# Moving the sink exponential two steps down ScalarE's queue in a windowed-attention stage

## The diff under test

ScalarE's list in `pairs` gets another order. The exponential of the sink, which stood directly behind the exponential of the tile's last head, comes two steps later, behind `high_p` of the step. Nothing else is changed.

```diff
                 act.wait_ge(es_d, START + t + 1)
                 nc.scalar.activation(es[j], es[j], ACT.Exp).then_inc(es_e, 1)
-            pairs(act, ((exponent, 0), (exp_sink, 0), (high_p, -1)))
+            pairs(act, ((exponent, 0), (high_p, -1), (exp_sink, -2)))
```

## The computation

```python
s_band = jnp.where(mask[None, :, None, None], s_band, NEG_INF)
s_ctx = jnp.einsum('bnqhgd,bchd->bnhgqc', qb, kc).astype(jnp.float32) * ATTN_SCALE
s_sink = jnp.broadcast_to(sink..., s_band.shape[:-1] + (1,))
p = jax.nn.softmax(jnp.concatenate([s_band, s_ctx, s_sink], -1), axis=-1)
o = einsum(p_band, vb) + einsum(p_ctx, vc)
```

## The kernel as it stood

| | |
|---|---|
| median of 3 runs | 2356.53 us (2355.9 to 2357.95) |
| profiled execution, its own time | 2356.53 us |
| its span, first to last instruction | 2354.7 us |
| attention stage in the span | about 739 to 983 us |
| mean granted TensorE clock over the span | 0.893 |

### Profiler output for the unedited kernel

The page is one execution under the profiler, slowest core; times in us unless marked ns, Lnnn a source line. Parts: engine busy times, 40 slices in busy tenths (PEclk is TensorE's granted clock), DMA queues, the critical chain, the costliest instruction groups (busy, mean ns, idle before and its releaser), DMA issues. The chain is left out here.

```text
span 2354.7 us, 41853 instructions
## 1 busy us (share of the span) xinstructions
PE 1865.1 (79%) x12124; PEld 1089.5 (46%) x12125; DVE 1536.9 (65%) x1840; ACT 982.0 (42%) x1254; POOL 425.9 (18%) x383
## 2 busy tenths in 40 slices
PE   6869999965333999699997189999999889999920
PEld 1147767742112777555554044545444444445410
DVE  1264544447787999766775852666677898765538
ACT  2022223218553888722221041444556666554312
POOL 0000000000000222121221221222323333222217
PEclk9979999987666999898887589999999999999965
DMA  9621111010114111223332363888699999976636
GB/s 357 217 80 41 67 36 45 28 41 0 57 54 167 60 61 59 69 93 121 107 122 86 117 232 64 274 276 272 225 322 301 375 374 375 357 267 198 184 99 232
DMA packets 162351, 383.51 MB, mean 163 GB/s; under 512 B 17620, under 2 KB 30324, under 8 KB 161268
## 3 DMA queue, kind: packets, MB, share of 16 engines
q1 hardware_dynamic: 145160, 320.40, 37.2%
q0 software_dynamic: 14832, 54.01, 9.5%
q10 hardware_dynamic: 2304, 8.39, 1.0%
HBM read 313.51 MB, written 69.26 MB: 163 GB/s over the span
## 5 line engine op out<-in xcount | busy, mean ns | idle before, releaser
L1876 PE MATMUL ps<-arena 128*128 x1200 | 459.0, 383 | 45.7 <-DVE arena L1796 45.6
L1796 DVE SCALAR_TENSOR_TENSOR arena<-arena 128x2048 f32 (+1 forms) x186 | 421.1, 2288 | 107.0 <-ACT arena L1740 51.3
L1877 PE MATMUL ps<-arena 128*128 x1200 | 458.3, 382 | 0.0
L1878 PE MATMUL ps<-arena 128*128 x1200 | 457.9, 382 | 0.0
L555 PE MATMUL ps<-arena 128*128 128x256 f16 (+1 forms) x2448 | 325.3, 295 | 21.5 <-DVE arena L466 21.5
L1734 ACT ACTIVATE arena<-arena 128x2048 f32 (+1 forms) x124 | 233.3, 1908 | 148.6 <-DMA arena<-w 64.0
L555 PEld LDWEIGHTS ps<-arena 128*128 128x128 f16 x2448 | 242.2, 100 | 99.0 <-issue 15.5
L1876 PEld LDWEIGHTS ps<-arena 128*128 128x128 f16 x1200 | 118.0, 98 | 186.5 <-issue 60.4
L1878 PEld LDWEIGHTS ps<-arena 128*128 128x128 f16 x1200 | 118.2, 99 | 140.9 <-issue 4.2
L1877 PEld LDWEIGHTS ps<-arena 128*128 128x128 f16 x1200 | 118.0, 98 | 131.6 <-issue 3.3
L820 PE MATMUL ps<-arena 128*128 128x512 f32 (+1 forms) x160 | 76.5, 643 | 108.6 <-DVE arena L725 71.5
(11 more groups left out here) (271 smaller groups left out, 2917.6 us busy)
## 6 DMA issues: line engine op xcount, KB each, us to landing
arena<-w SPq DMA_DIRECT2D x186, 1024.0 KB, 12.8
arena<-w_mod SPq DMA_DIRECT2D x12, 2048.0 KB, 9.4
h_d<-arena SPq DMA_DIRECT2D x17, 512.0 KB, 3.0
x_d<-arena SPq DMA_DIRECT2D x17, 512.0 KB, 2.6
arena<-x SPq DMA_DIRECT2D x8, 1024.0 KB, 5.5
arena<-x SPq DMA_DIRECT2D x16, 512.0 KB, 4.4
arena<-x_d SPq DMA_DIRECT2D x16, 512.0 KB, 4.1
out<-arena ACTq DMA_DIRECT2D x16, 512.0 KB, 2.9
```

The costliest lines, as they stand in the source:

```text
L1796: return nc.vector.scalar_tensor_tensor(dst, src, scale, high, ALU.mult, ALU.subtract)
L1876: pe.matmul(out, high, part(buf, whi, at, 512), start=first, stop=False)
L1877: pe.matmul(out, high, part(buf, wlo, at, 512), start=False, stop=False)
L1878: return pe.matmul(out, low, part(buf, whi, at, 512), start=False, stop=last)
```

## Measured

The kernel now needs 1.7% more time.

The changed kernel takes 2395.4 us (median of 4 runs, 2394.61 to 2397.26) against 2356.71 us (4 runs, 2355.9 to 2357.95) of the kernel before: 1.0167 times as long, 95% interval 1.0154 to 1.0179, or 38.7 us more. The forecast was 2398 us.

What follows compares the result with a forecast made beforehand. VectorE's stream was taken to decide in the attention stage's ring of short waits. Lateness of 24.6 + 1.0 us plus 16 us of clock made 41.6 us, so 2356.5 us became 2398 us, range 2379 to 2409 us.

Steps and rivals of the forecast that it cites:

- What bounds the stage: Attention-stage tile boundaries: VectorE's stream decides, all three engines ending up behind `normalise(7)`, with `low_p(8)` queued behind it.
- The margin: Attention stage: the reciprocal is ready 2.48 to 2.97 us before `normalise` starts, over the first 15 tiles.
- the proportional rivals: Follow-up forecasts for smaller moves of the sink's exponential: cost proportional to delay, 24 us and 32 us; no chance given.
- The lateness, 24.6 + 1.0 us: Attention stage: `normalise` starts later, costing 24.6 us over the first 15 tiles and 1.0 us at the last.
- rival 3: Attention stage: the ring of engines absorbs part of the lateness, say half remains, 2369 us; chance 0.06.
- The clock, 16 us: Attention stage: longer TensorE gaps drop its clock at about 12 of 15 inner boundaries, 1.3 us each, 16 us.
- Rival 1: Attention stage: the lateness comes but TensorE's clock holds, 2382 us (2379 to 2386); chance 0.24.
- Rival 2: Attention stage: TensorE's clock falls at every boundary and stays low longer, above 2409 us; chance 0.06.
- What was taken for zero: ScalarE's small shifts, GpSimd's other work and the store counted as nothing; later stages only moved, up to one or two us.
- the 41.6 us: Whole forecast slowdown: 24.6 and 1.0 us of lateness plus 16 us of clock.
- ScalarE's freed 0.1 us: Time left free behind `exponent(7)`, before a copy that waits for PE anyway: counted as nothing, bound 1.6 us of gain.

Runs made afterwards that it cites:

- the filled kernel: Changed kernel with 16 extra matmuls of unused results in each tile but the first, just ahead of TensorE's boundary gap: 2382.1 us, ratio 1.0106.
- the repeated profile: The changed kernel run again with nothing altered: 2396.6 us, ratio 1.0159 against the kernel before.
- the kernel without the power: Changed kernel with GpSimd's reciprocal power replaced by a product of constants, output not normalised: 2349.6 us, ratio 0.9965, with fewer expert blocks.

## Review

### Why the prediction was right

**What bounds the stage.** VectorE's queue, with `normalise(7)` ahead of `low_p(8)`: right for the two kernels that were compared. The transposes waited 42.4 us for `low_p` in the changed one, and taking `low_p(8)` out from behind `normalise` gained 8.6 us of the stage in the kernel before. Two readings were incomplete. At about every second boundary of the kernel before, `exponent(10)` and not `low_p(8)` is the last that the transposes wait for: the earlier trace rows puts 9.7 us to it, and in the next tile it ends at 824.50 where `low_p(8)` ends at 824.44. With so little between them the sum did not suffer. And the prediction names one way for the lateness, while `values(8)`, which it only has behind `transposes(10)` in the queue, wait for `normalise(7)` themselves. That second way alone passed on some 23 us when the first was opened.

**The margin.** I had read 2.48 to 2.97 us. A move of about 2.66 us (2.36 to 2.71 by the trace) cost 2.1 us in the stage, one of about 3.5 us cost 13.7 us without the clock, one of about 4.28 us 25.9 us. Those three are what a margin and a straight line behind it give; the proportional rivals are out.

**The lateness, 24.6 + 1.0 us.** Measured with the clock held: 25.9 us. `normalise` started at 2.62 to 2.82 us behind the sink's exponential; I had 2.59 + 0.17 = 2.76. The step from the reciprocal's end to VectorE was 0.20 to 0.23 us at 12 tiles and 0.03 to 0.04 us at the other four, which is below the 0.11 us of my bounds; that the mean is the 0.17 us that I had taken is luck. Nothing was absorbed: rival 3 fell.

**The clock, 16 us.** Measured 16.0 us, 11 falls of 1.5 us where I had 12 of 1.3. That the product met is luck: the second profile of the same kernel gives 19.2 us. That a gap of 2.7 us costs clock here was a guess from another stage's rows, and the least safe step; how little I knew is shown by the gaps of 2.0 us, where I expected hardly any falls and there were 11. Rival 1, the clock holding, is what the filled kernel shows on purpose, at 2382 us, as forecast for it. Rival 2 showed itself once, in one fall of double length in the repeated profile.

**What was taken for zero.** The output stage was 3.6 us shorter in this execution. Its own time at the lower clock was 68.0 us instead of 75.8, and that differs from kernel to kernel whatever the attention stage does. The attention stage grew by 41.9 us, which the 41.6 us had met, and the total by 38.9 us. That is the whole of the error of 2.6 us, and it went beyond the one or two us that I had allowed for it. ScalarE's freed 0.1 us brought nothing that could be seen.

### What to carry to other kernels

When a small instruction is moved in a hand-written order, follow what hangs on it across the engines up to a fixed point, add up that chain, and compare it with the margin there: up to the margin the move is nearly free, and beyond it every tenth of a microsecond is paid once for each tile. Then ask what stands in the queue behind the instruction that waits; putting the work that others need ahead of it was worth more here (8.6 us of the stage in the kernel before) than anything that the move itself could have gained. But look for every way by which its lateness reaches the others: with that queue opened, the move still cost 26.3 us of the stage, through the one PSUM bank that the next tile's values need. And a stall on TensorE's path has a second price in its clock: here 16 us came on top of 26 us.

### What the runs showed of the hardware

In the attention stage the granted clock fell behind gaps of TensorE of 1.9 to 2.0 us at 11 of 14 boundaries, and behind gaps of 2.6 to 2.8 us at 11 of 15 in one execution of the changed kernel and at 12 in another. It stayed at 1.00 with 15 gaps of 1.06 to 1.15 us in the kernel before and with 15 of 1.2 to 1.36 us in the kernel without the power. The gap alone does not decide: with `low_p` ahead of `normalise` the clock fell twice, behind gaps of 1.36 and 1.35 us, and held behind a third of 1.36 us. A fall lasted 3.4 us, once 6.8 us, and one of 3.4 us cost 1.3 to 1.6 us of stage time, so the loss has a part that varies by some us between runs of the same kernel. Matmuls with unused results in the gap, 1.7 us for each tile, held the clock and gave back 16 us of the stage, though TensorE did more work; in the kernel before, whose gap cost no clock, half as many in the same place gained nothing.

A power on GpSimd of 128x8 numbers took 1.64 us, an addition or a product of the same shape 0.20 us. VectorE started 0.03 us behind the end of the power in some tiles and 0.20 to 0.23 us behind it in others.
